# Head values transposed straight to their place, r multiplied on later, and weight sums in two planner items

## The chip, the cores and the metric

The kernel runs on the 8 cores of one Trainium2 chip. Each core works on 4 of the 32 sequences and does the same program on its own data, with no traffic between cores. The metric is the device time of the slowest core in microseconds (us).

## The reference

One layer of a hybrid encoder block on x (32 x 2048 x 1024), with 16 meta tokens put ahead of each sequence:

```
u = rms_norm(h, g_pre);  proj = u @ w_in
(c_b, c_c, c_x, c_z, q, k, v, r, lr_f, lr_b, m_a, m_b) = split(proj)
# A: short convolution
y_conv = c_b * conv3(c_c * c_x, conv_w) * silu(c_z);  p_conv = y_conv @ w_out_c
# B: gated linear attention, 4 heads, forward and backward in chunks
o = o_f + o_b                       # per head 256 values
o = rms_norm(o, gla_g)              # per head
y_gla = o * silu(r);                p_gla = y_gla @ w_out_g
merged = sigmoid(m_a) * p_conv + sigmoid(m_b) * p_gla
out = merged @ w_out;               h + rms_norm(out, g_post)
```

## The kernel before

Activations lie transposed (channels on partitions, 2048 positions along the free axis): `uT` holds u, `onT` the gated head values, `ycT` the convolution's result. A core's program has four batches (b = 0 to 3), each with these stages:

- Stage 0 loads 16 tiles of x, normalizes and transposes them into `uT` (chains L, SA, SB, SC, ST; the staging buffers of a later batch lie in `onT`).
- Phase 1 (`phase1`) runs over the heads s = 0 to 3 and halves of the sequence. `D1` holds the k, q and v products. `F1` makes gates, `F2` carries the forward state (`f_P`), whose keys are transposed by `f_tr` in two pieces g = 0, 1 through the one buffer `KTf`. The backward pass of head s - 1 goes through units u = 0 to 7: scores (`b_S`, into the score buffers `SM`), state (`b_T`, `b_P`), head values (`b_O`), norm factor (`b_N`) and scaled head values (`b_M`, into one of two buffers `ON`).
- `b_O` also takes the square sums by an ACT Square, whose elementwise output is not used and goes into `ON`. `b_X` transposes `ON` by a crossbar DMA into the single buffer `oX`, and `b_T2` multiplies `oX` by silu(r), which `r_unit` has put into `onT`.
- `D2` holds the convolution's products (`conv_units`: cc and cx, z, cb for each of 8 channel blocks j and two halves hh) and the r products. In a conv of the first half the order is cc, cx, r, z, r, cb.
- Stage 6 (`stage6`) makes the four merge products (ma, oc, mb, og) for 512 x 512 blocks by Winograd's form of Strassen's scheme: 7 products in place of 8. It takes sums of activations (`tsums`, chains TU, TY, TO) and sums of weights. The weight sums are made once, in batch 0, by `prep` (n = 0 to 31): load 512 KB of `w_pairs` into `OS`, a cast, four additions and a second cast, then two stores to the DRAM tensor `wst`. Stage 6 reads them from `wst` in the order of n, two items per group, 16 groups p, g.
- Stage 7 (`stage7`) does the output product, the norm and the residual. Stages 6 and 7 run once per half of the sequence; the convs of the second half stand between.

The order on every engine is made on the host by a list scheduler (`ListScheduler`): it holds chains of items in a fixed order of rank, has a cost for each instruction, and takes the first chain whose next item would not make TensorE wait; an item that only uses other engines is taken when its first instruction can start by then. `after` names the items that must have been taken before. On the chip each engine, and the SP queue that issues nearly all DMAs, runs its own list strictly in order and waits on semaphores. The first use of a weight block in batch 0 is a casting DMA from the GpSimd queue. Chain `D2` is the last of the list, so it fills what the others leave, and its items go in its own order.

## Time and profile before

| | |
|---|---|
| median of 3 runs | 2980.72 us (2980.63 to 2982.89) |
| profiled execution | 2982.28 us; span of its slowest core, 5, 2980.7 us |
| spans of the 8 cores | 2962.9 to 2980.7 us |
| TensorE (PE) busy | 2815.6 us, 94% of the span |
| VectorE (DVE), ScalarE (ACT), GpSimd (POOL) | 68%, 53%, 35% |
| mean granted TensorE clock | 0.98 |

The profiled execution is one of the kernel on the slowest core. An engine's "idle before" names what released it; "SPq" is the in-order queue that issues DMAs.

### The profile page before, as it was taken

The page shows a single profiled execution, that of the slowest core. Times are in us where ns is not written, and L with a number is a line of the kernel's source. Part 1 is how long each engine was busy: PE and PEld are TensorE (multiplying, and loading weights), DVE is VectorE, ACT ScalarE, POOL GpSimd, SP SyncE. Part 2 cuts the span into 40 slices and gives each one's busy share as a digit, 9 for nine tenths or more (in the row PEclk, how much of TensorE's full clock was granted, in tenths as well). Part 3 has the DMA queues.
Part 4 walks back from the last instruction along what each step waited for, and adds up shares of the span by engine and source line. Part 5 has one row for each costly group of instructions (what it writes and reads, how often), then busy time and mean ns, then how long its engine had stood idle before and what let it go on. Part 6 is the DMA issues. An engine that isn't in the chain of part 4 may idle for free.

```text
span 2980.7 us, 54122 instructions; the slowest of 8 cores (2962.9 to 2980.7 us)
## 1 busy us (share of the span) xinstructions
PE 2815.6 (94%) x15740; PEld 1477.2 (50%) x15740; DVE 2015.2 (68%) x2995; ACT 1575.4 (53%) x2897; POOL 1030.3 (35%) x1413
## 2 busy tenths in 40 slices
PE   6998989599999999999999999999999999999998
PEld 3555544244456665444445665444445656544443
DVE  5667687376676778667567678757657677766665
ACT  5656545233467774443457775343346777443243
POOL 4456564233232324323142223423223232432223
PEclk9999999799999999999999999999999999999999
DMA  9788857494562323575473332449356232244444
GB/s 217 155 157 173 173 142 211 137 273 156 177 172 70 75 58 81 158 218 175 149 201 102 76 69 64 117 153 272 127 179 167 69 74 59 71 156 148 143 136 168
DMA packets 366879, 422.98 MB, mean 142 GB/s; under 512 B 216432, under 2 KB 248176, under 8 KB 366080
## 3 DMA queue, kind: packets, MB, share of 16 engines
q1 hardware_dynamic: 357664, 402.55, 47.9%
q0 software_dynamic: 8928, 16.98, 4.1%
q8 instruction: 135, 2.21, 0.3%
q14 instruction: 152, 1.25, 0.2%
HBM read 324.65 MB, written 65.60 MB: 131 GB/s over the span
## 4 chain that ended last, share of the span: by engine, by line
PE 78%; DMA 8%; DVE 5%; issue 4%; ACT 2%; POOL 2%; SPq 1%; DVEq 0%; POOLq 0%; ACTq 0%
PE ps L488 78%; DMA sb_OX<-sb_ON 2%; DMA sb_W<-wst 2%; DMA sb_KT<-sb_GR 1%; DVE sb_onT L514 1%; DMA sb_ycT<-x 1%; DMA wst<-sb_OS 1%; DVE sb_GR L514 1%; SPq L545 1%; DVE sb_CS L518 1%; SPq L548 0%; POOL sb_stat L695 0%; ACT sb_ON L505 0%; DMA sb_W<-wsc 0%; DVE sb_ON L518 0%
## 5 line engine op out<-in xcount | busy, mean ns | idle before, releaser
L488 PE MATMUL ps<-sb_uT,sb_W 128*128 128x512 bf16 (+3 forms) x7680 | 1606.3, 368 | 22.6 <-DMA sb_W<-wst 12.8
L488 PEld LDWEIGHTS ps<-sb_uT,sb_W 128*128 128x128 bf16 (+1 forms) x7680 | 727.8, 98 | 772.7 <-issue 61.0
L505 ACT ACTIVATE sb_CS<-ps 128x512 f32<-128x512 f32 (+3 forms) x480 | 268.7, 567 | 334.9 <-PE ps L488 320.4
L514 POOL TENSOR_TENSOR sb_GR<-sb_CS 128x512 bf16<-128x512 f32 x128 | 166.5, 1303 | 571.4 <-DVE sb_CS L518 564.5
L488 PE MATMUL ps<-sb_GR 128*128 128x512 bf16 (+2 forms) x1792 | 350.9, 320 | 6.1 <-DVE sb_ycT L518 2.8
L488 PE MATMUL ps<-sb_GR,sb_W 128*128 128x512 bf16 x1072 | 267.4, 383 | 17.6 <-ACT sb_CS L505 8.4
L514 DVE TENSOR_TENSOR sb_CS<-ps,sb_CS 128x512 f32<-128x512 f32 (+3 forms) x288 | 180.8, 628 | 96.8 <-PE ps L488 64.5
L518 DVE SCALAR_TENSOR_TENSOR sb_CS<-sb_CS,sb_convw 128x512 f32<-128x512 bf16 x256 | 220.7, 871 | 35.1 <-ACT sb_CS L505 23.1
L488 PEld LDWEIGHTS ps<-sb_GR 128*128 128x128 bf16 x1792 | 165.3, 99 | 144.3 <-issue 8.1
L488 PE MATMUL ps<-sb_W,sb_uT 128*128 128x256 bf16 x2048 | 236.7, 273 | 0.0
L505 ACT ACTIVATE sb_ON<-ps 128x256 bf16<-128x256 f32 (+1 forms) x288 | 117.9, 409 | 212.0 <-DMA sb_OX<-sb_ON 114.2
L488 PEld LDWEIGHTS ps<-sb_W,sb_uT 128*128 128x128 bf16 x2048 | 198.0, 98 | 31.2 <-issue 2.7
L514 POOL TENSOR_TENSOR sb_CS<-sb_CS 128x512 f32<-128x512 f32 x128 | 162.9, 1276 | 125.0 <-DVE sb_CS L518 103.5
L523 POOL TENSOR_SCALAR sb_SB<-sb_TB,sb_dcol 128x256 bf16<-128x256 f32 x128 | 67.0, 524 | 399.4 <-DVE sb_TB L518 309.1
L695 POOL TENSOR_TENSOR sb_stat<-sb_stat,sb_cst 128x2 f32<-128x2 f32 (+2 forms) x257 | 187.8, 731 | 38.5 <-POOL sb_stat L523 0.7
L505 ACT ACT_TABLE_LOAD x134 | 171.9, 1283 | 46.7 <-PE ps L488 38.6
L523 POOL TENSOR_SCALAR sb_stat<-sb_stat 128x2 f32<-128x2 f32 (+2 forms) x257 | 80.6, 314 | 309.3 <-ACT sb_TB L505 156.7
L488 PEld LDWEIGHTS ps<-sb_GR,sb_W 128*128 128x128 bf16 x1072 | 104.8, 99 | 150.0 <-issue 29.1
L523 POOL TENSOR_SCALAR sb_GR<-sb_TF,sb_dcol 128x256 bf16<-128x256 f32 x128 | 74.6, 583 | 297.1 <-DVE sb_TF L518 243.5
L897 DVE TENSOR_TENSOR_SCAN sb_AT<-sb_smask,sb_AT 128x1024 f32<-128x1024 bf16 x64 | 146.0, 2316 | 37.9 <-ACT sb_AT L505 37.6
L505 ACT ACTIVATE sb_TB<-ps 128x1024 bf16<-128x1024 f32 x64 | 65.6, 1025 | 186.3 <-PE ps L488 186.3
L518 DVE SCALAR_TENSOR_TENSOR sb_TB<-sb_TB,sb_dcol,ps 128x256 f32<-128x256 f32 x224 | 106.8, 477 | 69.8 <-PE ps L488 56.8
(156 smaller groups left out, 3860.9 us busy)
## 6 DMA issues: line engine op xcount, KB each, us to landing
sb_W<-wsc SPq DMA_DIRECT2D x272, 256.0 KB, 2.9
sb_W<-wst SPq DMA_DIRECT2D x128, 512.0 KB, 4.4
sb_W<-wst SPq DMA_DIRECT2D x128, 384.0 KB, 3.5
sb_onT<-x SPq DMA_DIRECT2D x50, 512.0 KB, 6.4
sb_GR<-x SPq DMA_DIRECT2D x40, 512.0 KB, 5.8
sb_OS<-w_pairs SPq DMA_DIRECT2D x32, 512.0 KB, 5.3
y<-sb_GR SPq DMA_DIRECT2D x32, 512.0 KB, 3.8
sb_ycT<-x SPq DMA_DIRECT2D x32, 512.0 KB, 6.1
```

Source lines behind the costliest of these rows:

```text
L488: S.add("pe", lambda e: e.matmul(out, lhsT=lhsT, rhs=rhs, start=start, stop=stop, skip_group_check=skip), r, w, cost=max(0.025, free_n(rhs ...
L505: S.add("act", lambda e: e.activation(out=out, in_=in_, func=func, **kw), r, w, table=TABLE.get(func), cost=0.17 + 0.82e-3 * free_n(in_) + ...
L514: S.add(eng, lambda e: e.tensor_tensor(out=out, in0=a, in1=b, op=op), r, w, cost=ecost(eng, free_n(out), narrow(out, a, b)))
L518: S.add("dve", lambda e: e.scalar_tensor_tensor(out=out, in0=in0, scalar=scalar, in1=in1, op0=op0, op1=op1), r, w, cost=0.21 + 1.05e-3 * f ...
L523: S.add(eng, lambda e: e.tensor_scalar(out=out, in0=in0, scalar1=s1, scalar2=s2, op0=op0, op1=op1), r, w, cost=c)
L545: return S.add(q, lambda e: e.dma_start(out=out, in_=in_), r, w, semkey=semkey, nbytes=nbytes)
L695: S.add("pool", lambda e: e.tensor_tensor(out=out, in0=out, in1=cst[0:np_, 0:n], op=ALU.pow), w + ["cst"], w, cost=0.6)
L897: S.add("dve", lambda e: e.tensor_tensor_scan(out=r_ap, data0=smask[:], data1=r_ap, initial=0.0, op0=ALU.mult, op1=ALU.add), e_k + ["smask ...
```

## The change

- **Head values.** `b_X` now makes two crossbar DMAs per unit, of 128 positions x 256 channels each, from `ON` straight to the place in `onT`. The buffer `oX`, `b_T2` and its chain BT are gone. `r_unit` writes silu(r) into a small buffer `rS` and multiplies `onT` by it on VectorE. So an r product may only be taken after its head's last transposition: r 0 to 5 go with the convs 4 to 9, four places later, and r 6 and 7 into stage 6 after the groups ma and oc of p = 0.
- **Square.** Its unused output goes to the score buffer `SM` of the same unit. `b_O` no longer waits for a transposition; `b_M` waits for that of two units before.
- **Forward keys.** In batches 1 to 3 `f_tr` uses two buffers, one per piece, so that piece g waits for the same piece of the half before.
- **Conv order.** cb of a conv goes behind cc and cx of the next one; the weight blocks are reserved in the new order.
- **Weight sums.** The six steps of an item are two: the first cast; then the four additions, all on GpSimd, with the last cast. The first loads wait for z of conv 0 and no longer for r of conv 0.

```diff
-        KTf = Buf("KT", 0, KB)
+        KTf = [Buf("KT", 0, KB), Buf("MT", 0, KB)]
...
-        oX = Buf("OX", 0, KB)
+        rS = [Buf("OX", 0, KB), Buf("CS", 15 * KB, KB)]
...
-        def f_tr(H, g):
+        def f_tr(H, g, t):
             s_ap, s_k = H.kin(0, g * 512, 512)
-            o_ap, o_k = KTf(BF16)
-            dtr(o_ap.rearrange("p (c t) -> p c t", t=128), s_ap, s_k, o_k, ("ktf",), 1 << 17)
...
+            o_ap, o_k = KTf[t](BF16)
+            dtr(o_ap.rearrange("p (c t) -> p c t", t=128), s_ap, s_k, o_k, ("ktf", t), 1 << 17)
...
-                o_ap, o_k = ON[u % 2](BF16, (1 - z) * 256, 256)
+                o_ap, o_k = SM[u % 2](BF16)
                 act(o_ap, bank[:, z * 256:(z + 1) * 256], AF.Square, bk, msk + o_k, scale=1.0 / 16.0, accum=ms[:, z:z + 1])
...
-        def b_X(u):
-            s_ap, s_k = ON[u % 2](BF16)
-            o_ap, o_k = oX(BF16)
-            dtr(o_ap.rearrange("p (c t) -> p c t", t=128), s_ap, s_k, o_k, ("ox",), 1 << 17)
-
-        def b_T2(H, u):
+        def b_X(H, u):
             n0 = 6 - 2 * (u % 4)
-            x_ap, x_k = oX(BF16)
             full = REG["onT"][:, :].rearrange("p (k t) -> p k t", t=2048)
-            a = H.t0 + n0 * 128
-            o_ap = full[:, H.hd * 2:H.hd * 2 + 2, a:a + 256].rearrange("p d (z t) -> p d z t", t=128)
-            o_k = [g for d in range(2) for g in onT[H.hd * 2 + d](BF16, a, 256)[1]]
-            tt("dve", o_ap, o_ap, x_ap.rearrange("p (z d t) -> p d z t", d=2, t=128), ALU.mult, o_k + x_k, o_k)
+            for z in range(2):
+                a = H.t0 + (n0 + z) * 128
+                s_ap, s_k = ON[u % 2](BF16, z * 256, 256)
+                o_k = [g for d in range(2) for g in onT[H.hd * 2 + d](BF16, a, 128)[1]]
+                dtr(full[:, H.hd * 2:H.hd * 2 + 2, a:a + 128], s_ap, s_k, o_k, ("ox", u % 2, z), 1 << 16)
 
         def r_unit(h, j, s):
             bank, bk = nps()
             proj(h, 0, 128, s * 512, 512, bank, bk)
             o_ap, o_k = onT[j](BF16, s * 512, 512)
-            act(o_ap, bank[:, 0:512], AF.Silu, bk, o_k)
+            t_ap, t_k = rS[s % 2](BF16)
+            act(t_ap, bank[:, 0:512], AF.Silu, bk, t_k)
+            tt("dve", o_ap, o_ap, t_ap, ALU.mult, o_k + t_k, o_k)
...
+                            last = (me + (1,) if g else pm + (3,)) if b == 0 else pm + (2 * g + 1,)
...
+            convs = [Conv(b, 0, j) for j in range(8)] + [Conv(b, 1, j) for j in range(2)]
+            for i, c in enumerate(convs):
+                seq = c.ca()
+                ru = r_units(b, i - 4) if i > 3 else []
+                seq += ru[:2] + (convs[i - 1].cb() if i else []) + c.cz() + ru[2:]
+                for x in seq:
+                    put("D2", *x)
+            for x in c.cb():
+                put("D2", *x)
+
+        def r_units(b, j):
+            h = w2.reserve(("r", j))
+            return [(lambda q=q: r_unit(h, j, q), ("r", b, j, q), [("ox", b, j // 2, 7)]) for q in range(4)]
...
-            tsums("TO", oview, tP, ("to", b, hh), [[("og", b, 0, 7, 1)] if hh else [("T2", b, 3, 7)] +
-                                                   ([("og", b - 1, 1, 7, 1)] if b else []), []])
+            tsums("TO", oview, tP, ("to", b, hh), [[("og", b, 0, 7, 1)] if hh else [("r", b, 5, 3), ("O", b, 3, 0, 7)] +
+                                                   ([("og", b - 1, 1, 7, 1)] if b else []), [("r", b, 7, 3)]])
...
+                    if not hh and p == 0 and g == 2:
+                        for x in r_units(b, 6) + r_units(b, 7):
+                            put("D2", *x)
...
-                eng = min(("pool", "dve"), key=lambda e: max(S.free[e], S.free["pe"]) + ecost(e, 256, False))
-                tt(eng, out[0], a[0], b_[0], op, a[1] + b_[1], out[1])
+                tt("pool", out[0], a[0], b_[0], op, a[1] + b_[1], out[1])
...
-            put("LP", load, ("pl", n), [("prepc", n - 2)] if n > 1 else [("r", 0, 0, 3)])
+            put("LP", load, ("pl", n), [("prepc", n - 2)] if n > 1 else [("z", (0, 0, 0), 1)])
...
-            for i, fn in enumerate(ops):
+            for i, fn in ((0, ops[0]), (5, lambda: [f() for f in ops[1:]])):
```

## Rows read from the trace of the kernel before

**Rows 1.** Page, part 1: busy time, share and instructions of each engine.

```profile
PE 2815.6 (94%) x15740; PEld 1477.2 (50%) x15740; DVE 2015.2 (68%) x2995; ACT 1575.4 (53%) x2897; POOL 1030.3 (35%) x1413
```

**Rows 2.** Windows, core 5: length, then busy (x) per engine, clock, DMA share, GB/s.

```profile
60.00:420.00 360.00, 329.54 (x2175) 193.56 (x2174) 253.07 (x429) 223.10 (x421) 207.65 (x298) 0.96 0.80 162
480.00:600.00 120.00, 85.86 (x356) 36.31 (x354) 59.23 (x94) 45.38 (x77) 31.87 (x34) 0.84 0.59 177
...
820.00:1080.00 260.00, 258.47 (x1691) 156.59 (x1689) 182.55 (x287) 187.70 (x324) 76.37 (x125) 1.00 0.39 99
...
1143.00:1146.00 3.00, 3.00 (x17) 2.05 (x17) 2.90 (x4) 0.00 (x0) 0.71 (x1) 0.50 0.00 0
...
1980.00:2040.00 60.00, 59.16 (x276) 26.66 (x274) 42.53 (x56) 25.19 (x45) 18.87 (x20) 1.00 0.71 219
```

**Rows 3.** Waits of PE from 480 to 600 us: total, times, longest.

```profile
PE ps L488 <- DMA sb_W<-wst: 33.3, 4, 14.3
```

**Rows 4.** Tile view of w_pairs: ns min/median/max, first and last start.

```profile
L545 SPq DMA_DIRECT2D sb_OS<-w_pairs x32: 332/380/941, 93.8 to 565.2; - x32
```

**Rows 5.** Timeline of ACT: z of conv 0, last r of conv 0.

```profile
72.33 0.60 ACT L505 ACTIVATE sb_CS<-ps 128x512 bf16<-128x512 f32 x1 [0.98 <-PE ps L488]
...
95.85 0.60 ACT L505 ACTIVATE sb_onT<-ps 128x512 bf16<-128x512 f32 x1
```

**Rows 6.** Tile view of sb_OS: the additions on the two engines.

```profile
L514 POOL TENSOR_TENSOR sb_OS<-sb_OS x68: 711/729/2736, 103.1 to 581.3; 128x256 f32<-128x256 f32 x42, 128x256 bf16<-128x256 f32 x26
...
L514 DVE TENSOR_TENSOR sb_OS<-sb_OS x42: 409/425/1341, 139.3 to 579.8; 128x256 f32<-128x256 f32 x22, 128x256 bf16<-128x256 f32 x20
```

**Rows 7.** Waits of PE from 820 to 2980 us.

```profile
PE ps L488 <- DMA sb_KT<-sb_GR: 19.1, 5, 5.9
PE ps L488 <- ACT sb_CS L505: 8.1, 3, 3.2
```

**Rows 8.** Timeline of PE in batch 1: start, us, idle before.

```profile
1134.94 0.38 PE L488 MATMUL ps<-sb_GR,sb_KT 128*128 128x256 bf16 x2
...
1142.92 1.01 PE L488 MATMUL ps<-sb_GR,sb_KT 128*128 128x256 bf16 x4 [5.87 <-DMA sb_KT<-sb_GR]
...
1221.08 1.82 PE L488 MATMUL ps<-sb_GR,sb_W 128*128 128x512 bf16 x4 [3.18 <-ACT sb_CS L505]
```

**Rows 9.** Timeline of the SP queue and of DVE, same stretch.

```profile
1137.92 0.87 DVE L518 SCALAR_TENSOR_TENSOR sb_ON<-ps,sb_stat,sb_glag 128x256 bf16<-128x256 f32 x2
...
1138.88 1.18 SPq L548 DMA_TRANSPOSE sb_OX<-sb_ON  x1
...
1140.21 5.81 SPq L548 DMA_TRANSPOSE sb_KT<-sb_GR  x2
```

**Rows 10.** Timeline of DVE around the first groups of stage 6, batch 1.

```profile
1213.99 0.41 DVE L514 TENSOR_TENSOR sb_onT<-sb_onT,sb_OX 128x512 bf16<-128x512 bf16 x1
...
1219.04 0.68 DVE L514 TENSOR_TENSOR sb_LR<-ps,sb_LR 128x512 f32<-128x512 f32 x1
```

**Rows 11.** Timeline of POOL and DVE where both ran 1024-wide sums.

```profile
1129.09 4.65 POOL L514 TENSOR_TENSOR sb_GR<-sb_uT 128x1024 bf16<-128x1024 bf16 x2
...
1131.68 2.34 DVE L514 TENSOR_TENSOR sb_onT<-sb_onT,sb_OX 128x512 bf16<-128x512 bf16 x1
```

**Rows 12.** Waits over the span: ACT, and the SP queue's longest.

```profile
ACT sb_ON L505 <- DMA sb_OX<-sb_ON: 114.2, 50, 7.6
...
SPq L221 <- PE ps L488: 1242.8, 367, 13.5
```

**Rows 13.** Tile view of sb_OX: the transpositions on the SP queue.

```profile
L548 SPq DMA_TRANSPOSE sb_OX<-sb_ON x128: 1172/1180/2803, 130.5 to 2634.0; - x128
```

**Rows 14.** Groups from 820 to 1142 us: r's Silu, multiplication, cb of batch 1.

```profile
L505 ACT ACTIVATE sb_onT<-ps 128x512 bf16<-128x512 f32 x28 | 15.9, 596 | 1.8 <-PE ps L488 1.6
L514 DVE TENSOR_TENSOR sb_onT<-sb_onT,sb_OX 128x512 bf16<-128x512 bf16 x23 | 11.5, 500 | 1.2 <-DMA sb_OX<-sb_ON 0.7 <-ACT sb_onT L505 0.5
...
L514 DVE TENSOR_TENSOR sb_ycT<-ps,sb_CS 128x512 bf16<-128x512 f32 x12 | 8.3, 688 | 7.1 <-PE ps L488 6.8
```

81 lines of the change are left out of this document (41 added, 40 removed).

## The prediction, made blind

> **What bounds the kernel now.** I read the page's busy shares first. TensorE is busy 2815.6 of 2980.7 us [rows 1]; nothing else comes near, so a change that removes no matmul can only take out time in which TensorE stands still or runs at its lower clock. The idle part is 165 us, 5.5% of the span. Next the windows by stage, to see where it lies. A window of batch 2's merge products has 276 matmuls of 512 columns in 59.16 busy us, 0.2143 us each; it is the yardstick for a fed stage and loses 0.84 us in 60 [rows 2]. The same stage in batch 0, 480 to 600 us, holds only 356 such matmuls, worth 356 x 0.2143 = 76.3 us: 43.7 of 120 us are lost, and the mean granted clock is 0.84 [rows 2]. The waits of TensorE there say why: 33.3 us in four waits for weight blocks that come from `wst` [rows 3], the weight sums that are still being made. The window ahead of it, 60 to 420 us, has 30.5 us without TensorE work and a clock of 0.96; the attention part of batch 1, 820 to 1080 us, has 1.5 us [rows 2]. Last, the waits of the later batches: 19.1 us for transposed keys in five waits, 8.1 us for ACT in three [rows 7]. So of what can be won, batch 0's merge stage holds the most, and three places that come back in each later batch hold the rest.
>
> **The change part by part.**
>
> A, the weight sums. Their 32 loads run from 93.8 to 565.2 us, 471.4 / 31 = 15.2 us apart [rows 4], and the merge stage wants two items per group of 28 matmuls, 28 x 0.2143 = 6.0 us. Two steps where six stood: each former step had to find its engine free and its input ready by the scheduler's TensorE time, behind the step before it. The gate also moves from the last Silu of r, 95.85 us, to the second Silu of z, 72.33 us [rows 5]: 23.5 us. And r 6 and 7 stand ahead of the third group: 64 matmuls, 64 x 0.2143 = 13.7 us more for all later groups. 23.5 + 13.7 = 37.2 us is already more than the 33.3 us of waits, with the old pace. So I let the waits go. Such a stage then loses 0.84 per 60 us, 1.7 in 120: at most 43.7 - 1.7 = 42 us are won. I take 38, for a first wait that remains. The lower bound is 20, if the moved gate buys little because the loads get slower: an item moves 960 KB, and about 11 items that now start after 420 us would go ahead of it, 30 GB/s over 360 us on top of 162, which takes the DMA share from 0.80 to an estimated 0.95 [rows 2]. In return at least 42 additions move from VectorE (0.425 us) to GpSimd (0.729 us) [rows 6]: 18 us off one engine, 31 onto the other, which is busy 208 of 360 us in the first part [rows 2].
>
> B, the second buffer for forward keys. In batch 1 TensorE waits 5.87 us at 1142.92 for transposed keys [rows 8]. The SP queue shows the cause: the key transposition is issued at 1140.21, behind one of `ON` at 1138.88, which had to wait for VectorE's `b_M` at 1137.92 [rows 9]. It could not stand earlier in the queue, since piece 1 overwrites the buffer that the products at 1134.94 still read. With a buffer each, both pieces are issued when the keys are made. After the wait the clock is 0.50, its lower level of 1.2 GHz, for the 3 us of the window from 1143 [rows 2]: 1.5 us lost. All five waits and three such clock drops are 19.1 + 4.5 = 23.6 us. I take 18, since something else on the queue will be late now and then; bounds 8 and 23.
>
> C, the head of stage 6. TensorE waits 3.18 us at 1221.08 [rows 8]. VectorE's list holds the last `b_T2` at 1213.99, then sums of `onT` that need it, and only at 1219.04 the fold that the merge product waits for [rows 10]. Now the last sums wait for r 7, and 13.7 us of r products stand between the second and third group, in which VectorE can catch up. The three waits are 8.1 us [rows 7], with half-clock time like B's some 11 to 13. I take 8. Bounds: 13 won, or 6 lost if og waits for the sums behind r 7 (one group of 6.0 us lies between them).
>
> D, batch 0 from 60 to 420 us. For: `b_O` no longer waits on ACT for a transposition, 114.2 us in 50 waits over the span [rows 12]; of the 30.5 us of TensorE idle time perhaps half could go, 15. Against: the last cast of an item now follows four GpSimd additions, 4 x 0.729 = 2.9 us, and if it is given to ACT, ACT stands behind it, 32 x 2.9 = 93 us in all. ACT has 360 - 223 = 137 us free there and GpSimd 152 [rows 2], so most is covered; without that cover the 31 us of GpSimd time above would be paid. I take 5 us slower, bounds 15 faster and 31 slower.
>
> E, the crossbar transfers. 128 more of them at 1.18 us of SP time [rows 13] are 151 us. The SP queue waits 1242.8 us for TensorE alone, to free weight buffers [rows 12], so its time is there; a transfer behind the second half of such a pair is 1.2 us later. Key transpositions are now issued ahead, weights are fetched several blocks ahead. I take 0, bounds 0 and 5. The multiplications are as many and as wide as before, on the same engine: 0. Square's output in `SM` costs the same pass: 0. Nothing of SP's list waits for a multiplication any more.
>
> F, the order of the fill. Convs go ahead of r, so early fill has more VectorE work per matmul and late fill less; VectorE is busy 183 of 260 us in batch 1's attention part [rows 2], which covers it. 0, except for rival 2.
>
> Sum: 38 + 18 + 8 - 5 = 59 us. The profiled execution took 2982.3 us, 1.6 above its span and 1.6 above the median of the runs: 2982.3 - 59 - 1.6 = 2922 us.
>
> **Weighed against the trace.** A GpSimd pair of sums ran from 1129.09 for 4.65 us, and a VectorE multiplication that began inside it took 2.34 us where its group's mean is 0.50 [rows 11, 14]. The Trainium skill, SBUF — State Buffer, section "SBUF: two separate sides", says that a VectorE instruction with two SBUF inputs and a GpSimd one that reads SBUF hold a shared port pair for their whole length, and the other is shut out; the trace agrees with 2.34 against 0.50. By that rule the additions put on GpSimd shut VectorE out for up to their full 31 us, and the sum would be 26 us less; by the free time of the row, D stays at 5. That is rival 3.
>
> **The rivals.**
>
> Rival 1: one of the two large stalls stays. The sums come no faster because the DMAs are near full (0.95, above), or another SP entry takes the place of the late key transposition. For it: the share of 0.80 already; the queue runs in order. Against: the gate alone is worth 37 us of the 33. Half of A, or all of B, is missing: 2922 + 19 = 2941.
>
> Rival 2, slower: the r products hold `D2` up. `D2` runs in its own order, and r may now only be taken after its head's last transposition. The old fill says how near that is. From 820 to 1142 us, when head 2's last multiplication begins, batch 1 did 28 Silus of r, 7 blocks, and 12 cb halves, 6 convs [rows 14]. An r block has 32 matmuls, 6.9 us; a conv 13.7 us (16400 columns in cc and cx, 6.9, and 32 matmuls in z and cb, 6.9). With cc, cx and z of conv 6 that is 48 + 82 + 10 = 140 us of fill. The new order has, ahead of the first r that needs head 2, convs 0 to 6 (96), cc, cx and z of conv 7 (10), cc and cx of conv 8 (7) and four r blocks (27): also 140. There is no slack, so each us by which a head is later than before is paid by TensorE, with some 1.5 us of low clock. Five us at 16 heads are 16 x 6.5 = 104: 3026 us. It decides from 59 / 16 = 3.7 us a head. Against it: heads lose waits (the 114.2 us of ACT), the old heads ended with `b_T2`, which the new condition leaves out, and no wait of the early attention part is on TensorE now.
>
> Rival 3: in batch 0 GpSimd's additions shut VectorE out and hold ACT up, so D costs 31 and not 5: 2922 + 26 = 2948; with A or B short as well, within 0.2% of before.
>
> **How the numbers follow.** Forecast 0.62, rival 1 0.13, rival 2 0.11, rival 3 0.14. The forecast's own range is 2900 to 2945. All gains at their bounds, 42 + 23 + 13 + 15 = 93, give 2888, and rivals 1 and 3 together 2967; 2885 to 2968 leaves out rival 2 and a tail. 0.2%, 6 us, is about what a measurement of this kernel tells from no change. Faster: 0.62 + 0.13 + 0.10 of rival 3 = 0.85; same 0.04, the rest of it; slower 0.11.
>
> **What would show it.** A: no wait on `wst` over 2 us from 420 to 600 us, clock 1.00, the last `w_pairs` load before about 470 us. B: no wait of TensorE on `sb_KT` over 2 us after 820 us. C: no 3 us wait at the third group. D: TensorE busy 320 to 335 of the 360 us. Rival 2: TensorE waits ahead of r matmuls, at heads' ends. The prediction is wrong if batch 0's merge stage still starves, or if new waits of several us stand at every head.

## The result, and the profile after

The changed kernel takes 0.9936 of the time before, 95% interval 0.9911 to 0.9962: 19 us less, on 2980.7 us, where 59 were forecast. Its profiled execution took 2960.34 us. The gain is about a third of the forecast one, and the time lies inside the range of 2885 to 2968. Only undisturbed executions are compared, here and below. In the changed kernel's rows the helpers' line numbers are 4 higher (matmul L492, ScalarE L509, VectorE L518 and L522, DMA L549, crossbar L552).

Page, part 1, of the changed kernel, against [rows 1]:

```profile
PE 2811.1 (95%) x15740; PEld 1475.3 (50%) x15740; DVE 1970.0 (67%) x2889; ACT 1547.8 (52%) x2921; POOL 1065.0 (36%) x1447
```

TensorE has the same instructions, and 147.7 us without work where there were 165.1. The windows, core 3, columns as in [rows 2]:

```profile
60.00:420.00 360.00, 321.08 (x2109) 188.13 (x2107) 232.83 (x390) 216.03 (x408) 223.67 (x310) 0.96 0.87 174
420.00:480.00 60.00, 41.09 (x215) 20.58 (x213) 43.78 (x75) 33.19 (x76) 37.81 (x51) 0.85 0.60 155
480.00:600.00 120.00, 113.44 (x505) 50.12 (x506) 69.52 (x100) 50.67 (x90) 39.93 (x40) 0.96 0.52 163
820.00:1080.00 260.00, 251.56 (x1692) 156.53 (x1690) 191.32 (x304) 177.31 (x350) 92.19 (x151) 0.99 0.36 96
```

Batch 0's merge stage, 480 to 600 us, now does 505 matmuls where it did 356. At 0.2143 us each that is 108.2 us of work and 11.8 lost, against 43.7: 32 us are won there. But 60 to 420 us loses 38.9 us of TensorE time where it lost 30.5, and 420 to 480 us is busy for 41.09 us with 215 matmuls where the kernel before was busy for 52.10 with 253:

```profile
420.00:480.00 60.00, 52.10 (x253) 24.87 (x252) 43.67 (x74) 25.36 (x61) 35.74 (x44) 0.91 0.59 154
```

32 - 8.5 - 11.0 leaves some 12 us. Batch 1's attention part, 820 to 1080 us, is less full than before.

Waits of TensorE from 480 to 600 us, and then from 820 to 2980 us (total, times, longest), against [rows 3] and [rows 7]:

```profile
PE ps L492 <- ACT sb_W L509: 5.7, 3, 3.0
PE ps L492 <- POOL sb_SB L527: 1.7, 1, 1.7
```

```profile
PE ps L492 <- ACT sb_SB L509: 11.7, 3, 4.2
PE ps L492 <- POOL sb_SB L527: 5.5, 3, 2.0
...
PE ps L492 <- DMA sb_KT<-sb_GR: 2.2, 4, 0.6
```

All the waits that the prediction named are gone or nearly gone: `wst` in the merge stage, 33.3 us; the keys, 19.1 to 2.2; ScalarE's `CS`, 8.1, is no longer in the list. In their place stand three waits of about 4 us for `sb_SB`, one in each later batch, at its first backward units (914.48 us in batch 1).

Batch 0 has new waits too, ahead of the merge stage. From 420 to 600 us TensorE of the changed kernel waits for what the heads' own products read, 17 us with the five rows of `SB`, `GR`, `KT` and `SM` that its answer has (four of them here); in the kernel before there was one such wait, the last line:

```profile
PE ps L492 <- POOL sb_SB L527: 6.0, 3, 3.3
...
PE ps L492 <- DVE sb_GR L518: 4.1, 1, 4.1
PE ps L492 <- DMA sb_KT<-sb_GR: 3.5, 1, 3.5
...
PE ps L492 <- DVE sb_SM L987: 2.1, 2, 1.5
```

```profile
PE ps L488 <- POOL sb_SB L523: 4.2, 1, 4.2
```

The other cores agree: between 420 and 500 us all eight have such waits in the changed kernel, 15 to 17 us on each, where the kernel before has at most the one.

A second way to divide the time is by the stores of y: the first one of each batch is a mark that every kernel has, though not quite at the same work. Ahead of the first y TensorE does 3240 matmuls in the kernel before, e3, e4, e12 and e15, and 3213 in the others (medians of the cores): the new fill order takes 27 of 512 columns behind the mark, at 0.2143 us each some 6 us that move from batch 0 to batch 1. The table is worked out from the SP queue's rows of each trace. Every figure is the median over the eight cores, in us, with three more marks of batch 0 (last load of `w_pairs`, last store to `wst`, last crossbar issue of `sb_ON`):

```
kernel               w_pairs   wst  last  first |  batch 1  batches  | to the end
                      last   store  ON     y    |           2 and 3  | of the span
before                 559    576    462   635  |    681     1420    |   235
changed                493    521    486   621  |    688     1409    |   235
e3_before_kt2          562    580    464   640  |    690     1437    |   236
e4_before_sums         477    495    489   621  |    683     1422    |   235
e12_before_kt2_sums    480    497    492   625  |    692     1438    |   235
e7_one_xfer            491    510    474   611  |    692     1410    |   235
e13_after_kt1          500    527    493   627  |    695     1424    |   235
e9_sums_either         456    487    506   637  |    699     1412    |   235
e1_pool_cast           501    525    469   616  |    690     1411    |   235
e5_after_oldsums       541    558    456   611  |    702     1413    |   235
e8_on3                 488    516    495   631  |    694     1406    |   235
e14_later_gate         502    523    494   630  |    701     1409    |   235
e15_old_conv_order     522    550    466   632  |    707     1461    |   236
e16_on3_pool_cast      491    521    486   623  |    693     1408    |   235
e18_after_no_xbar      472    494    500   622  |    699     1416    |   236
e17_six_pool           532    554    479   615  |    700     1409    |   235
e19_six_pool_cast      566    586    467   639  |    701     1412    |   235
```

How far such a figure can be read: the changed kernel and e13 have the same instructions in the same order on all engines and queues until 839 us, and yet differ by 7 us at the last crossbar issue and by 6 at the first y. The kernel before and e3, and e4 and e12, are such pairs too (equal until 843 and 818 us); they differ by 2 and 3 us at the crossbar issue and by 5 and 4 at the first y. Batches 2 and 3 repeat better: the kernels whose edit touches batch 0 alone (e1, e5, e9, e14, e17, e19) have 1409 to 1413 there.

By the marks batch 0 came 14 us earlier, of 33 forecast (A and D together), batch 1 became 7 us longer, and batches 2 and 3 became 11 us shorter. With the 27 matmuls put back, some 8 us are won in batch 0 and batch 1 is about as long as before: 8 of 33 and 11 of 26 forecast (B and C), an estimate.

### The profile page after: what moved, and what is told of

Its sections match the earlier page's. It is cut to its first block, busy times and chain, and to the rows that moved or that the text cites. A ratio compares the mean times of both kernels' runs of the same rounds, so it can differ in the third digit from the quotient of the medians.

```text
span 2958.8 us, 54281 instructions; the slowest of 8 cores (2949.3 to 2958.8 us)
## 1 busy us (share of the span) xinstructions
PE 2811.1 (95%) x15740; PEld 1475.3 (50%) x15740; DVE 1970.0 (67%) x2889; ACT 1547.8 (52%) x2921; POOL 1065.0 (36%) x1447
## 4 chain that ended last, share of the span: by engine, by line
PE 78%; DMA 7%; SPq 4%; issue 3%; DVE 3%; POOL 3%; ACT 2%; POOLq 0%; DVEq 0%; ACTq 0%
PE ps L492 78%; SPq L552 3%; POOL sb_OS L518 1%; SPq L549 1%; DMA wsc<-sb_W 1%; DMA wst<-sb_OS 1%; DMA sb_KT<-sb_GR 1%; DMA sb_ycT<-x 1%; DMA sb_W<-wst 1%; DMA sb_uT<-sb_ycX 1%; DMA sb_onT<-sb_ON 1%; DMA sb_onT<-x 0%; DMA sb_uT<-sb_ycT 0%; DVE sb_GR L518 0%; POOL sb_ycT L518 0%
## 5 line engine op out<-in xcount | busy, mean ns | idle before, releaser
L492 PE MATMUL ps<-sb_uT,sb_W 128*128 128x512 bf16 (+3 forms) x7680 | 1608.5, 370 | 22.0 <-DMA sb_uT<-sb_ycX 7.5
L492 PEld LDWEIGHTS ps<-sb_uT,sb_W 128*128 128x128 bf16 (+1 forms) x7680 | 728.6, 98 | 780.9 <-issue 66.1
L509 ACT ACTIVATE sb_CS<-ps 128x512 f32<-128x512 f32 (+3 forms) x544 | 304.5, 569 | 285.7 <-PE ps L492 273.6
L518 POOL TENSOR_TENSOR sb_GR<-sb_CS 128x512 bf16<-128x512 f32 x128 | 166.5, 1303 | 659.8 <-DVE sb_CS L522 654.4
L492 PE MATMUL ps<-sb_GR 128*128 128x512 bf16 (+2 forms) x1792 | 350.8, 319 | 9.2 <-DVE sb_GR L518 4.1
L492 PE MATMUL ps<-sb_GR,sb_W 128*128 128x512 bf16 x1072 | 264.9, 381 | 6.7 <-ACT sb_LR L509 5.9
L522 DVE SCALAR_TENSOR_TENSOR sb_CS<-sb_CS,sb_convw 128x512 f32<-128x512 bf16 x256 | 247.2, 974 | 17.0 <-ACT sb_CS L509 6.3
L518 DVE TENSOR_TENSOR sb_CS<-ps,sb_CS 128x512 f32<-128x512 f32 (+3 forms) x288 | 181.2, 629 | 115.7 <-PE ps L492 81.0
L492 PEld LDWEIGHTS ps<-sb_GR 128*128 128x128 bf16 x1792 | 164.2, 98 | 149.4 <-issue 14.1
L492 PE MATMUL ps<-sb_W,sb_uT 128*128 128x256 bf16 x2048 | 234.9, 273 | 1.1 <-ACT sb_MT L509 0.9
L518 POOL TENSOR_TENSOR sb_CS<-sb_CS 128x512 f32<-128x512 f32 x128 | 168.2, 1317 | 167.1 <-DVE sb_CS L522 101.9
L492 PEld LDWEIGHTS ps<-sb_W,sb_uT 128*128 128x128 bf16 x2048 | 198.9, 98 | 32.3 <-issue 3.0
L492 PEld LDWEIGHTS ps<-sb_GR,sb_W 128*128 128x128 bf16 x1072 | 104.7, 98 | 135.6 <-issue 12.5
L509 ACT ACTIVATE sb_SM<-ps 128x256 bf16<-128x256 f32 x384 | 144.5, 378 | 35.3 <-PE ps L492 20.3
L509 ACT ACTIVATE sb_TB<-ps 128x1024 bf16<-128x1024 f32 x64 | 65.5, 1023 | 184.3 <-PE ps L492 184.2
L522 DVE SCALAR_TENSOR_TENSOR sb_TF<-sb_TF,sb_dcol,ps 128x256 f32<-128x256 f32 x240 | 114.5, 477 | 52.2 <-DVE sb_TF L522 17.4
L509 ACT ACTIVATE sb_GR<-sb_AT 128x1024 bf16<-128x1024 f32 x128 | 133.8, 1053 | 4.1 <-DVE sb_AT L901 3.7
```

The costliest lines, as they stand in the source:

```text
L492: S.add("pe", lambda e: e.matmul(out, lhsT=lhsT, rhs=rhs, start=start, stop=stop, skip_group_check=skip), r, w, cost=max(0.025, free_n(rhs ...
L509: S.add("act", lambda e: e.activation(out=out, in_=in_, func=func, **kw), r, w, table=TABLE.get(func), cost=0.17 + 0.82e-3 * free_n(in_) + ...
L518: S.add(eng, lambda e: e.tensor_tensor(out=out, in0=a, in1=b, op=op), r, w, cost=ecost(eng, free_n(out), narrow(out, a, b)))
L522: S.add("dve", lambda e: e.scalar_tensor_tensor(out=out, in0=in0, scalar=scalar, in1=in1, op0=op0, op1=op1), r, w, cost=0.21 + 1.05e-3 * f ...
```

## Experiments on batches 1 to 3

**e3_before_kt2**: the kernel before, with the second forward-key buffer alone.

```diff
-        KTf = Buf("KT", 0, KB)
+        KTf = [Buf("KT", 0, KB), Buf("MT", 0, KB)]
...
-  [("km",) + me + (0,)] + ([("P",) + me + (1,)] if g else [("P",) + pm + (3,)] if has_prev else []))
+  [("km",) + me + (0,)] + ([("P",) + last] if last[0] >= 0 else []))
```

> Kernel before with the second forward-key buffer alone (the spare 1 KB of MT takes every second group in batches 1 to 3). All theories: TensorE's waits on sb_KT after 820 us (19.1 us, 5 in the kernel before) fall under 3 us and the time falls by 12 to 22 us, to about 2964. No wait of TensorE on sb_SB over 2 us at the first backward units of batches 1 to 3, since the head values still go in one transfer a unit and the conv order is the old one. If the time falls by less than 8 us, the KT waits were not on the path and the changed kernel's gain after 820 us has another source.

Measured: 1.0079 (1.0059 to 1.0100), 24 us slower. The key waits did fall away, and other waits of more time came. Waits of TensorE from 820 us on:

```profile
PE ps L488 <- ACT sb_SB L505: 13.4, 3, 4.5
PE ps L488 <- DVE sb_GR L514: 12.9, 3, 4.5
...
PE ps L488 <- DVE sb_SM L983: 11.4, 4, 3.3
```

They stand mostly at the last head of a batch. TensorE, VectorE and GpSimd there in batch 2 (in batch 2 of the kernel before the one wait at this place was 5.8 us, for keys):

```profile
1867.19 0.27 PE L488 MATMUL ps<-sb_GR 128*128 128x128 bf16 x2 [4.53 <-DVE sb_GR L514]
...
1871.75 0.37 PE L488 MATMUL ps<-sb_GR,sb_SM 128*128 128x256 bf16 x1 [3.32 <-DVE sb_SM L983]
...
1879.65 0.37 PE L488 MATMUL ps<-sb_SB,sb_GR 128*128 128x256 bf16 x1 [4.47 <-ACT sb_SB L505]
```

```profile
1859.29 2.09 DVE L514 TENSOR_TENSOR sb_onT<-sb_onT,sb_OX 128x512 bf16<-128x512 bf16 x1 [2.64 <-DMA sb_OX<-sb_ON]
...
1862.09 4.35 DVE L518 SCALAR_TENSOR_TENSOR sb_CS<-sb_CS,sb_convw 128x512 f32<-128x512 bf16 x2
1866.36 0.68 DVE L514 TENSOR_TENSOR sb_GR<-sb_GR,sb_AT 128x1024 bf16<-128x1024 bf16 x1
```

```profile
1861.24 2.12 POOL L514 TENSOR_TENSOR sb_ycT<-sb_ycT 128x1024 bf16<-128x1024 bf16 x1
1863.51 2.38 POOL L514 TENSOR_TENSOR sb_AT<-sb_ycT 128x1024 bf16<-128x1024 bf16 x1
```

The product at 1867.19 waits for VectorE's multiplication at 1866.36. Ahead of that in VectorE's list stand a head value that waits 2.64 us for the crossbar, and two conv taps that take 4.35 us beside GpSimd's sums (such a tap alone took 0.74 us at 1901.54 in e13). So it seems that the key wait had hidden a VectorE queue that was no earlier; this was not followed in the kernel before. The 12.3 us of waits also cost clock: TensorE's granted clock is 0.81 from 1855 to 1875 us and 0.76 from 1875 to 1895.

An edit also moves more than the waits that it is aimed at. The host scheduler lays out every engine's list anew from the first place that the edit touches (TensorE's list in e3 differs from that of the kernel before from 857 us on), so that here and below two whole orders are compared.

**e13_after_kt1**: the changed kernel with one key buffer (the edit of e3 the other way round).

> Changed kernel with one forward-key buffer as before; the rest of the change stays. The second buffer alone made the kernel before 24 us slower, and with the new sums too 11 us slower. Theory RELIEF (the second buffer only pays once the crossbar part has taken work off VectorE, on which the heads' chains fall when the key wait is gone): the KT waits of TensorE after 820 us return (15 to 20 us in 3 to 6 waits) and the time rises by 8 to 18 us over the changed kernel, to about 2972. Rival KEY (the second buffer costs here too, since the waits for sb_SB at the first backward units of each batch, 11.7 us in 3, are its work): these three waits go, and the time falls by 8 to 20 us, to about 2948.

Measured: 1.0017 (1.0003 to 1.0032), 24 us over the changed kernel. The direction is that of theory RELIEF, the rows are not: only 7.4 us of key waits return, and longer waits stand again at the last head of each batch (batch 2 here):

```profile
PE ps L492 <- DMA sb_KT<-sb_GR: 7.4, 6, 3.2
```

```profile
1898.79 0.37 PE L492 MATMUL ps<-sb_SB,sb_GR 128*128 128x256 bf16 x1 [4.97 <-ACT sb_SB L509]
1903.53 0.37 PE L492 MATMUL ps<-sb_SB,sb_GR 128*128 128x256 bf16 x1 [2.45 <-POOL sb_SB L527]
```

With one buffer the last head is later (VectorE's last scan in batch 2, the running sum of its gates, begins at 1848 us, against 1794 in the changed kernel), no other matmuls stand ahead of its products, and the chain of the last head is bare. So the same buffer costs 24 us in the one kernel (17 of them in batches 2 and 3) and saves 24 in the other (15 of them there).

**e7_one_xfer**: the changed kernel with one crossbar transfer a unit, of double size, whose values land in the wrong blocks of the head's place.

```diff
-            for z in range(2):
-                a = H.t0 + (n0 + z) * 128
-                s_ap, s_k = ON[u % 2](BF16, z * 256, 256)
...
+            a = H.t0 + u % 2 * 512
+            s_ap, s_k = ON[u % 2](BF16)
+            o_ap, o_k = onT[H.hd * 2 + u % 4 // 2](BF16, a, 512)
...
```

> Changed kernel with one crossbar transfer a unit in the place of two, of double size, so that the 32 issues a batch that were added are gone; the head values land in the wrong blocks of their head's place (the amount of data and all the rest is as in the changed kernel). Theory QUEUE: TensorE's waits for sb_SB at the first backward units of batches 1 to 3 (11.7 us, 3) fall under 3 us, VectorE's waits for sb_onT<-sb_ON (12.6 us, 13) fall under 5, and the time falls by 10 to 18 us against the changed kernel, to about 2948. Rival CONV (those waits come with the new order of the conv chunks on VectorE): the three waits stay at 3 to 4 us each and the time stays within 4 us of the changed kernel.

Measured: 0.9901 (0.9881 to 0.9920), 10 us under the changed kernel. Its tile view of `sb_ON`, the transfers and VectorE's wait for them, and TensorE's first wait after 820 us:

```profile
L552 SPq DMA_TRANSPOSE sb_onT<-sb_ON x128: 1188/1198/6882, 165.6 to 2554.2; - x128
...
  DMA sb_onT<-sb_ON: 3.6, 5
```

```profile
PE ps L492 <- ACT sb_SB L509: 8.5, 3, 3.1
```

Half of each theory failed. The time fell as QUEUE said, and VectorE's waits for the transfers fell from 12.6 us to 3.6. But the three waits in the later batches mostly stayed (8.5 us of 11.7), and the table shows batches 2 and 3 unchanged, 1410 us against 1409. (e3's three waits of the same name stand at another place, the last head.) The gain lies in batch 0: the last crossbar issue 486 to 474 us, the first y 621 to 611.

**e15_old_conv_order**: the changed kernel with the old fill order, each conv block's last products right behind its z.

```diff
-                seq += ru[:2] + (convs[i - 1].cb() if i else []) + c.cz() + ru[2:]
+                seq += ru[:2] + c.cz() + ru[2:] + c.cb()
...
-                units += c.ca() + (convs[i - 1].cb() if i else []) + c.cz()
-            units += c.cb()
+                units += c.ca() + c.cz() + c.cb()
```

> Changed kernel with the conv blocks filled in the old order (each block's last products right behind its z, not behind the next block's first products); r's place and all else stay. Theory RELIEF (the change's gain in batches 1 to 3 comes from r's multiplications no longer standing behind the crossbar on VectorE): the time stays within 5 us of the changed kernel. Rival FILL (the gain is that of the fill order: more matmuls are ready where the last head of a batch is late): the waits of 3 us and more near the last head of each batch return and the time rises by 10 to 25 us.

Measured: 1.0190 (1.0176 to 1.0205), 76 us over the changed kernel, far past what FILL had said. Waits of TensorE from 820 us on, one of them in its row, the window around it, and VectorE in it:

```profile
PE ps L492 <- POOL sb_SB L527: 24.3, 13, 4.9
PE ps L492 <- ACT sb_SB L509: 17.7, 6, 3.8
```

```profile
1652.75 0.37 PE L492 MATMUL ps<-sb_SB,sb_GR 128*128 128x256 bf16 x1 [4.93 <-POOL sb_SB L527]
```

```profile
1640.00:1655.00 15.00, 7.37 (x52) 4.52 (x50) 10.27 (x24) 8.07 (x27) 5.51 (x12) 0.77 0.30 75
```

```profile
1650.63 0.88 DVE L522 SCALAR_TENSOR_TENSOR sb_ON<-ps,sb_stat,sb_glag 128x256 bf16<-128x256 f32 x2 [2.22 <-DMA sb_onT<-sb_ON]
1651.42 1.06 DVE L522 SCALAR_TENSOR_TENSOR sb_TB<-sb_TB,sb_dcol,ps 128x256 f32<-128x256 f32 x2
```

In these 15 us TensorE has 52 matmuls and stands still for more than half of the time, at a granted clock of 0.77. `b_M` waits 2.22 us for the crossbar, `TB` and `SB` stand behind it, and no other matmuls fill the time: each link of the head's chain becomes TensorE's wait.

**e12_before_kt2_sums** and **e18_after_no_xbar** give, with e15 and the changed kernel, the square of the crossbar part and the fill order, all with two key buffers and the new sums. e12 is the kernel before with the edits of e3 and e4 (below). e18 is the changed kernel with these taken back:

```diff
...
-            tt("dve", o_ap, o_ap, t_ap, ALU.mult, o_k + t_k, o_k)
+            act(o_ap, bank[:, 0:512], AF.Silu, bk, o_k)
...
-                ru = r_units(b, i - 4) if i > 3 else []
+                ru = r_units(b, i) if i < 8 else []
...
+                            put("BT", lambda H=H, u=u: b_T2(H, u), ("T2", b, s - 1, u),
+                                [("ox", b, s - 1, u), ("r", b, 2 * s - 1, 3)])
...
```

e18 also leaves out the changed kernel's wait of a head's first two units of scores for the last products of the head before, so the scores of such a unit can be overwritten before they are used; the instructions are the same. The version that keeps the wait was not measured, and may be slower. Nor is the step from e12 to e18 the fill order alone: the planner's conditions that came with the new order stand in e18 (a conv's first tap waits for the cb of the conv before; in batch 0 the casts of the output weights and the places of stage 7 among the convs have moved). e15 against the changed kernel is the order alone.

> Kernel before with the second forward-key buffer and the new weight sums, without the crossbar part (head values still go through one buffer and one transfer a unit, r before them). It is the sum of the two runs above if the parts do not meet: theory GPSIMD about 2955 (-8 and -18), rival ORDER about 2932 (-32 and -18). Against the changed kernel (2961) it says what the crossbar part is worth by itself: theory QUEUE (doubled transfers hold the SP queue and so the next b_M) says that the crossbar part gains in stage 6 about 24 us and gives back about 15.

> Changed kernel with the crossbar part undone (head values through one buffer and one transfer a unit, r before them and multiplied in by the unit's own VectorE instruction, square's junk where it was); second key buffer, new sums and new fill order stay. With e12 (neither part: ratio to before 1.0038), e15 (crossbar part without fill order: 1.0190) and the changed kernel (both: 0.9936) it closes a square. Theory MAKE-UP (the new order only fills the gaps that r's move leaves between a block's z and its last products, where r stood before): within 8 us of e12, ratio 1.001 to 1.006, and the whole 30 us between e12 and the changed kernel belong to the two parts together. Rival FILL (the order gains by itself): 15 to 40 us below e12, ratio 0.990 to 0.999.

Measured, with batches 2 and 3 together from the table:

```
two key buffers, new sums     old fill order              new fill order
r before the crossbar         1.0038 (1.0023 to 1.0053)   0.9995 (0.9974 to 1.0017)
                              1438 us (e12)               1416 us (e18)
r behind the crossbar         1.0190 (1.0176 to 1.0205)   0.9936 (0.9911 to 0.9962)
                              1461 us (e15)               1409 us (changed)
```

Neither MAKE-UP nor FILL alone fits. The fill order, with its conditions, gives 22 us in the two batches with r in its old place; by itself it gives 52 with r behind the crossbar. The crossbar part costs 23 with the old fill order and gives 7 with the new, little more than the 4 by which like batches differ. e12 also shows that e3 and e4 add up: +24 and -16 give +8, and +11 was measured.

## Experiments on batch 0

**e4_before_sums**: the kernel before, with the new weight sums alone.

```diff
-                eng = min(("pool", "dve"), key=lambda e: max(S.free[e], S.free["pe"]) + ecost(e, 256, False))
-                tt(eng, out[0], a[0], b_[0], op, a[1] + b_[1], out[1])
+                tt("pool", out[0], a[0], b_[0], op, a[1] + b_[1], out[1])
...
-  [("prepc", n - 2)] if n > 1 else [("r", 0, 0, 3)])
+  [("prepc", n - 2)] if n > 1 else [("z", (0, 0, 0), 1)])
...
-            for i, fn in enumerate(ops):
+            for i, fn in ((0, ops[0]), (5, lambda: [f() for f in ops[1:]])):
```

> Kernel before with the new weight sums alone (loads let go by the first z, adds on GpSimd, two items a step). Theory GPSIMD (the adds held to GpSimd make ScalarE wait and give back most of what the earlier sums win): TensorE's waits on wst fall from 33.3 us to under 5, ScalarE's waits for GpSimd's adds are near the changed kernel's 79 us, TensorE's busy time between 60 and 420 us falls by some 8 us as in the changed kernel, and the time is only 5 to 12 us under the kernel before, about 2973. Rival ORDER (the loss in batch 0 comes with the r multiplications and the crossbar order, not with the sums): busy time from 60 to 420 us is that of the kernel before within 3 us, and the time falls by 25 to 38 us, to about 2950.

Measured: 0.9946 (0.9930 to 0.9961), 16 us less, between the two. The `wst` waits go, and the next one is right behind them. TensorE at the first group that reads head values, and the crossbar issues of batch 0 (first to last; the kernel before ends at 468.3 us):

```profile
498.44 1.01 PE L488 MATMUL ps<-sb_onT,sb_W 128*128 128x512 bf16 x2 [12.99 <-DVE sb_onT L514]
```

```profile
L548 SPq DMA_TRANSPOSE sb_OX<-sb_ON x32: 1188/1218/4670, 154.5 to 495.2; - x32
```

The last head of batch 0 is 27 us later than before, and stage 6 waits 13 us for it. Two chains end in the merge stage, the sums and the heads. In the table the first y comes 53 to 60 us behind the last `wst` store where the sums are late (before, e3, e5, e19), and 131 to 137 us behind the last crossbar issue where the heads are (e4, e12, the changed kernel, e7, e13, e9, e8, e14, e16, e17, which has both late). e1, e15 and e18 fit neither, and the groups were made from this table itself. In the changed kernel:

```profile
489.19 2.41 SPq L552 DMA_TRANSPOSE sb_onT<-sb_ON  x2
```

```profile
493.62 0.43 DVE L518 TENSOR_TENSOR sb_onT<-sb_onT,sb_OX 128x512 bf16<-128x512 bf16 x1 [4.51 <-DMA sb_onT<-sb_ON]
```

Had the heads stayed at 462 us (the median of before), the first y would by the distance of e4 and e12, 132 to 133 us in the old fill order, have come at 594 to 595 us, some 40 before the old one: an estimate, and the forecast's size for A. The rest of the runs ask what holds the heads back.

**e9_sums_either** (adds on either engine, as in the minus lines of e4, but in two items), **e1_pool_cast**, **e5_after_oldsums** (adds on either engine, six items, early start) and **e14_later_gate**, each on the changed kernel:

```diff
 e1
-  f(2, 2)[1], o(0, 2)[1], engs=("act", "pool"))]
+  f(2, 2)[1], o(0, 2)[1], engs=("pool",))]
 e14
-  [("prepc", n - 2)] if n > 1 else [("z", (0, 0, 0), 1)])
+  [("prepc", n - 2)] if n > 1 else [("z", (0, 0, 1), 1)])
```

> Changed kernel with the adds of the weight sums on GpSimd or VectorE, whichever is free first, as before; still two items a step and the early start. Theory ENGINE (the heads of batch 0 come late, the last crossbar issue at 489 us against 468, since ScalarE stands 79 us behind GpSimd's adds): ScalarE's waits for GpSimd's sb_OS fall under 40 us, the last crossbar issue of batch 0 comes 8 us or more earlier, and the time falls by 6 to 15 us. Rival EARLY (they come late since the sums now run among the heads, whichever engine does them): the last crossbar issue moves by under 4 us and the time by under 4.

> Changed kernel with the last cast of each weight sum always on GpSimd, so that ScalarE no longer stands behind the adds that it depends on. Theory ENGINE: ScalarE's waits for GpSimd's sb_OS (79 us, 26) fall under 10 us and the time falls by 6 to 15 us, unless GpSimd becomes the bound of the sums: then the last load of w_pairs (498 us) moves past 520 and TensorE waits for wst again, by 5 to 20 us. Rival EARLY: the last crossbar issue of batch 0 stays within 4 us of 489 and the time within 4 us.

> Changed kernel with the weight sums in six items a step on either engine, as before, but still let go by the first z. It says what the two-item form gives over the early start alone. Theory ENGINE: the heads of batch 0 come earlier (last crossbar issue near 475) but the sums end later (last load past 530 us), TensorE's waits for wst return to 10 to 25 us, and the time is within 8 us of the changed kernel. Rival EARLY: the last crossbar issue stays near 489 and the time rises by the wst waits, 10 to 25 us.

> Changed kernel with the weight sums of batch 0 let go by the z projection of the second conv block in the place of the first, some 50 us later (first load at about 115 us against 67). Theory EARLY (the sums among the heads are what makes the heads late): the last crossbar issue of batch 0 (489 us) comes 8 us or more earlier, but the sums end past 530 us and TensorE waits for wst by 10 us or more; the time is 0 to 12 us above the changed kernel. Rival: the heads do not move (within 4 us), the sums end at about 540 us, and the time rises by 15 to 30 us.

Measured: e9 1.0028 (1.0017 to 1.0039), e1 0.9923 (0.9901 to 0.9945), e5 0.9936 (0.9924 to 0.9949), e14 1.0024 (1.0012 to 1.0035). ScalarE's waits for GpSimd's additions in the changed kernel, in e9 and in e5, from 60 to 600 us:

```profile
ACT sb_OS L509 <- POOL sb_OS L518: 58.1, 18, 7.0
ACT sb_ycX L509 <- POOL sb_OS L518: 21.3, 8, 6.7
```

```profile
ACT sb_ycX L509 <- POOL sb_OS L518: 14.8, 4, 4.6
ACT sb_OS L509 <- POOL sb_OS L518: 14.4, 6, 5.1
```

```profile
ACT sb_OS L509 <- POOL sb_OS L518: 4.2, 1, 4.2
```

For ENGINE: with no ScalarE behind the adds (e1) the last crossbar issue comes at 469 us, 17 earlier, though the time is only 4 us better, within its interval. Against it: e9 takes ScalarE's waits from 79.4 to 29.2 us, and the heads come at 506, the latest of all, and the time is 27 us over the changed kernel's. In e9 VectorE has its part in the block of adds. EARLY gets nothing from e14: a start 34 us later moves the heads by +8, about the scatter, and not earlier; the sums end as before (523 us), and yet the time is 26 us over the changed kernel's. e5 has the earliest heads (456 us) and the same time as the changed kernel: its sums end later (558 us), its first y comes 10 us earlier, and batch 1 takes it back. In batch 1's merge stage TensorE waits once more for a block of `wst`:

```profile
1196.10 3.37 PE L492 MATMUL ps<-sb_ycT,sb_W 128*128 128x512 bf16 x8 [6.80 <-DMA sb_W<-wst]
```

The eight matmuls behind the wait take 3.37 us; in the changed kernel eight of the same kind, at 1190.88 us, take 1.89 without a wait. e14, e17, e9 and e19 have the same wait, 4.9 to 6.6 us, and a batch 1 of 699 to 701 us; the changed kernel and e1 (688 and 690) have none over 0.5 us on their slowest cores. Why the block comes late was not followed.

**e17_six_pool** (the changed kernel with `for i, fn in enumerate(ops)`, adds on GpSimd) and **e19_six_pool_cast** (the same with the edit of e1):

> Changed kernel with the weight sums in six items a step, the adds still on GpSimd alone. Theory BLOCK (the heads of batch 0 are held up since four adds and a cast go in as one block, not where an engine is idle): the last crossbar issue of batch 0 comes at 455 to 475 us (489 in the changed kernel, 458 with six items on either engine), the sums end between 526 and 564 us, and the first store of y comes at 595 to 620 us against 626; time 5 to 20 us under the changed kernel. Rival ENGINE (GpSimd's adds hold the heads by themselves): the last crossbar issue stays at 480 us or later and the time within 5 us of the changed kernel or above it.

> As the six-item kernel with adds on GpSimd, and the last cast on GpSimd too, so that ScalarE has no part behind the adds. Theory BLOCK: within 6 us of the six-item kernel, since an item that waits for an idle engine holds nobody up wherever it runs. Rival ENGINE: ScalarE's waits for GpSimd's sb_OS go and the last crossbar issue comes 8 us or more earlier than in the six-item kernel; if GpSimd becomes the bound, the sums end past 560 us and TensorE waits for wst by 15 us or more.

Measured: e17 0.9935 (0.9907 to 0.9964), e19 1.0024 (0.9996 to 1.0051). e17's heads come at 479 and its first y at 615 us, both 6 to 7 us earlier, no more than the scatter; e19's at 467 and 639: with the adds and the last casts on GpSimd the sums end at 586 us, and TensorE stands for them again, as the second half of the rival had said (from 60 to 800 us):

```profile
PE ps L492 <- DMA sb_W<-wst: 38.7, 6, 18.3
```

e17 also takes ScalarE's waits for the additions, 79.4 us in the changed kernel, down to this (from 60 to 600 us):

```profile
ACT sb_OS L509 <- POOL sb_OS L518: 4.0, 3, 2.7
```

Its time is that of the changed kernel, with sums that end 33 us later. So a price of these waits does not show. BLOCK is supported where the adds may go to either engine (heads at 456 in six items, e5, and 506 in two, e9), not shown where they are all on GpSimd; and in none of these six runs did earlier heads bring a gain in time that is clear of the interval.

**e8_on3** (three buffers for the normalised head values, one Silu buffer) and **e16_on3_pool_cast** (the same with the edit of e1):

```diff
-        rS = [Buf("OX", 0, KB), Buf("CS", 15 * KB, KB)]
+        rS = [Buf("CS", 15 * KB, KB)]
-        ON = [Buf("ON", i * KB, KB) for i in range(2)]
+        ON = [Buf("ON", i * KB, KB) for i in range(2)] + [Buf("OX", 0, KB)]
...
```

> Changed kernel with three buffers for the normalised head values in the place of two (the third is one of r's two Silu buffers, so r has one). One transfer a unit in the place of two gave 11 us, nearly all of it before the first output of batch 0 (first store of y 617 us against 626). Theory BUFFER (b_M on VectorE stands behind the transfers since its buffer is still being read): with three buffers VectorE's waits for sb_onT<-sb_ON (12.6 us, 13) fall under 4 and the first store of y comes at 617 to 621. Rival ISSUE (the 1.2 us that SP needs for each of the 256 transfers delays what is queued behind them, key transfers and weight loads): the first store stays within 3 us of 626 and the time within 4 us of the changed kernel.

> Changed kernel with three head-value buffers and the last cast of the weight sums on GpSimd, a candidate that leaves nothing out. If the gains of the two add up (cast on GpSimd alone: 4 us under the changed kernel, within its interval; three buffers: 0 to 9 us by theory BUFFER) the time is 4 to 13 us under the changed kernel, about 2952; if the planner's order of batch 0 decides instead, it can fall on either side by some 10 us, and the first store of y, not the waits named here, will show it.

Measured: e8 1.0000 (0.9990 to 1.0010), 19 us over the changed kernel; e16 0.9943 (0.9930 to 0.9955). Both theories missed e8: VectorE no longer waits for a buffer of head values, and batch 0 is 10 us later, with the sums as early (516 us) and the heads at 495. But e8 does not test the third buffer alone. With one Silu buffer VectorE waits 121.8 us over the span for ScalarE ahead of r's multiplications, against 89.5 (52.4 and 37.1) in the changed kernel. e16 has one edit more, and its first y comes at 623. Of the versions that leave nothing out none beats the changed kernel outside its interval; e1 is nominally 4 us faster.

## Why the prediction came out as it did

A, the sums: right about the wait, which is gone, and, by the estimate above, about the size that it would have alone (some 40 us with the heads at 462). Two of the signs that it set failed: the last load before 470 us came at 498, and the clock of 1.00 was 0.96 in the merge stage and 0.85 from 420 to 480 us.

D, batch 0 from 60 to 420 us, taken at +5: the term of the first miss. It was costed by the free shares of ScalarE and GpSimd over 360 us, and these were ample (the windows above). In its own window it came out near, at 8.5 us, and its sign, 320 to 335 busy us, held with 321.08. But the heads are a chain, and it ended 24 us later (486 against 462); the loss fell behind the window, 11.0 us from 420 to 480 us, a stretch that has no term in the sum. By the marks 14 us came of A's 38, and some 8 of them are won, so that D as a whole is +24 to +30, at the upper end of its bounds of -15 to +31. That the heads bind is shown by TensorE's waits for their products on all eight cores and by e4's row; the ten kernels with one distance agree.

The table also splits these 24 us, with one execution for each step and a scatter of up to 7. The new sums alone move the last crossbar issue by +27 (e4). The crossbar part moves it by -26 (e12 to e15), which is D's half in favour, taken at 15. The new fill order moves it by +20 (e15 to the changed kernel). With r in its old place the last two are +9 and then -14 (e12, e18, the changed kernel). Over the 17 kernels the heads come the later the earlier the sums end (correlation of the medians -0.81). This fits sums and heads that compete for batch 0; for which engine or queue is not settled. e5, e15, e19, e1 and e7 move the heads earlier by 30, 20, 19, 17 and 12 us, each by another means, e9 and e18 later by 20 and 14; the rest is within the scatter or near it.

B, the second key buffer, taken at -18, and F, the fill order, taken at 0: the second miss. B's waits went as forecast, 19.1 to 2.2 us. What the step left out is who is late next: `SB`, `SM` and `GR` of the last head, behind VectorE, 37.7 us in e3. By itself B is worth +24; in the changed kernel it is worth -24, 15 of them in batches 2 and 3 (e13), not far from the 18, but there the rest of the change costs 4 us in these batches (1424 against 1420) where C's 8 were to be won. The fill order, which the prediction costed at nothing by VectorE's share, is the part that decides batches 2 and 3: 22 or 52 us there, and 76 us in the whole kernel when it alone is undone. By e15's rows it hides the heads' chains behind other matmuls. By the marks batch 1 is longer than before in every kernel run (683 to 707 us against 681). With the new fill order some 6 us of that are the 27 matmuls, and in five runs the late block of `wst` adds 5 to 7 us and slow matmuls behind it; the rest stays open. Whether the key buffer pays with the fill order alone, or needs r's new place too, was not measured: one key buffer with the new fill order and r in its old place was not run.

C, the head of stage 6: the three waits for `CS` are gone as said; their 8 us can't be told apart from F's.

E, the crossbar transfers, taken at 0 with a bound of 5: e7 measured 10, most of it in batch 0, past the bound (the scatter there is 6). The step looked at the SP queue's free time and at its waits for TensorE. What it left out is `b_M`: VectorE now waits for the transfers of a buffer that it is to fill again, as here in batch 1 of the changed kernel (TensorE, VectorE, SP queue):

```profile
914.48 0.37 PE L492 MATMUL ps<-sb_SB,sb_GR 128*128 128x256 bf16 x1 [3.68 <-ACT sb_SB L509]
```

```profile
912.47 0.87 DVE L522 SCALAR_TENSOR_TENSOR sb_ON<-ps,sb_stat,sb_glag 128x256 bf16<-128x256 f32 x2 [1.06 <-DMA sb_onT<-sb_ON]
```

```profile
911.86 5.01 SPq L552 DMA_TRANSPOSE sb_onT<-sb_ON  x4
```

e7 takes most of these waits away and gains nothing in batches 2 and 3, so this row shows where a link is late, not what it costs. Where e7's 10 us in batch 0 come from is not shown.

Rival 1 (2941) had a cause that did not occur: neither large stall stayed. Rival 2's mechanism, r behind the last transposition of a head, is seen in batch 0 (VectorE's 4.51 us at 493.62) and, without the new fill order, in e15 at +45 us over e12. Its sum had set the new order's matmuls against the old and found no slack; in batches 2 and 3 the changed kernel pays nothing for r's place all the same (1409 us against e18's 1416). Rival 3's number, 2948, is the nearest of all, and its 31 us for D is near the +24 to +30 above, but by another mechanism: that is luck. The change did not shut VectorE out of batch 0 more than before. Its conv taps, which read SBUF alone, took as long from 60 to 480 us (mean 888 ns in the kernel before, 865 in the changed one):

```profile
L518 DVE SCALAR_TENSOR_TENSOR sb_CS<-sb_CS,sb_convw 128x512 f32<-128x512 bf16 x40 | 35.3, 888 | 1.5
```

```profile
L522 DVE SCALAR_TENSOR_TENSOR sb_CS<-sb_CS,sb_convw 128x512 f32<-128x512 bf16 x40 | 34.5, 865 | 3.0 <-ACT sb_CS L509 1.4
```

The groups of VectorE that did become slower there, the scans most of all (from 2444 to 2622 ns each, 14 of them), add up to some 6 us, an estimate from the groups' means, and not to 26. The rival's second half, ScalarE held up by the additions, is real at 79.4 us in the changed kernel, but e17 brings these waits down to 4.0 us and leaves the time as it was, and e9 cuts them and becomes slower.

## What to carry to other kernels

A wait in the profile is a bound on a gain only if one knows what is late next; put the work that feeds the same instruction by its other inputs on a line of times before the wait is priced, the second chain above all. Let the terms of a sum cover the whole span: the loss here fell between two windows that had one. Where matmuls of another kind fill the gaps, the order of the fill is a term of its own and decides what a removed wait is worth: one and the same buffer was worth +24 or -24 us. Before a stage is read from two traces, see how far it moves with the same instructions, up to 7 us in batch 0 here, against 4 in 1410 for the two steady batches, and whether the same work lies ahead of its mark.
